# Attention scores from two fp32r products of 128 rows a head, with keys and queries split into high and low parts

## What was changed

Keys: for each head, one tile of 128 rows holds the 64 rows of the high part in the head's own half and the 64 rows of the low part (key minus high) in the other. ScalarE writes the high halves and VectorE the low halves, tile by tile, from panel step 21 on. Queries: for each block and each group of four heads, ScalarE writes the high part into both halves of a query tile, and VectorE writes the low part into the half of the head's rows in a second tile, whose other half is set to zero once for each layer and group. Two fp32r products over 128 rows, one for each query tile, then give a head's scores. Heads are issued one at a time, one at each step. The query splits of later blocks stand in the attention loop. Two selection rounds of block 3 move from the panels before the attention into the attention loop. The normed memory is kept as high beside low in one buffer, so that the other is free for the key tiles.

```diff
@@ -212,6 +212,8 @@
         key_shape = [P, KT, INDEX]
         key_hi = nc.alloc_sbuf_tensor_at("key_hi", key_shape, F32R, offset=arena_at + 14 * S * 4)
         key_lo = nc.alloc_sbuf_tensor_at("key_lo", key_shape, F32R, offset=arena_at + (14 * S + KT * INDEX) * 4)
+        heads_shape = [P, 2, 2, 2, 2 * P]
...
@@ -420,11 +424,14 @@
         selections = {p: (1, range(*r)) for p, r in {6: (0, 1), 7: (1, 3), 8: (3, 7), 9: (7, 11), 10: (11, 15), 11: (15, 16)}.items()}
         selections |= {p: (2, range(*r)) for p, r in {12: (0, 3), 13: (3, 4), 14: (4, 7), 15: (7, 10)}.items()}
         selections |= {p: (2, range(2 * p - 26, 2 * p - 24)) for p in range(18, 21)}
-        selections |= {p: (3, range(*r)) for p, r in {21: (0, 1), 22: (1, 2), 23: (2, 3), 24: (3, 5), 25: (5, 7)}.items()}
+        selections |= {p: (3, range(*r)) for p, r in {21: (0, 1), 22: (1, 2), 23: (2, 3), 24: (3, 4), 25: (4, 5)}.items()}
         mean_step, square_step, root_step = 20, 23, 25
         short_step = 2
         kv_pause = (19, 20)
-        last_selection = {i: n for n, i in enumerate((1, 5, 7, 9, 11, 13, 15, 17, 19), 7)}
+        last_selection = {i: n for n, i in enumerate((1, 3, 5, 7, 9, 11, 13, 15, 17, 19, 20), 5)}
+        key_splits = {first_panel["k"] + 3 + t: t for t in range(4)}
+        query_splits = {first_panel["vv"] + 2 + x: (0, x) for x in range(2)}
+        later_query_splits = {8 * b + 4 * x - 6: (b, x) for b in range(1, NB) for x in range(2)}
 
         def raw_part(n, k):
             part = raw[:, n % 2, 4 * k:4 * k + 4, :] if n in BY_TOKEN else raw[:, n % 2, :, k * P:(k + 1) * P]
...
@@ -476,6 +483,23 @@
         def norm_buffers(r):
 
             return (y_hi, y_lo) if 6 <= r <= 10 else (xn_hi, xn_lo)
+
+        def key_heads(l, hh):
+
+            return cut(normed_for(f"xk{l}")[1], hh)
+
+        def queries_of(b, x):
+
+            v = arena[:, (6 + 2 * x) * T:(8 + 2 * x) * T]
+            return v.rearrange("p (t q) -> p t q", t=2)[:, :, b * P:(b + 1) * P]
+
+        def head_part(x, low, odd, rows):
+
+            return q_heads[rows, x, low, odd, :].rearrange("p (t q) -> p t q", t=2)
+
+        def memory_part(name, low, kt):
+
+            return cut(normed_for(name)[0], kt)[:, low * MEM:(low + 1) * MEM]
 
         def rope_tile(key):
             kind_, t = key
...
@@ -636,15 +660,16 @@
 
             def scores(s):
                 b, hh = steps[s]
-                w = (b + 1) * P
+                w, x, tt = (b + 1) * P, hh // 4, hh // 2 % 2
                 if b == 0:
-                    pe.wait_ge(rope_v.sem, rope_v.at("tile", l, "k", hh // 2))
-                pair_banks = [take(("s", l, s + x), (dsa_v, ("s", l, s + x)), score_in) for x in range(2)]
-                for x in range(2):
-                    o = 64 * x
-                    pe.matmul(pair_banks[x][:, 0:w], cut(qkv, hh // 2)[o:o + 64, b * P:(b + 1) * P],
-                              cut(qkv, 4 + hh // 2)[o:o + 64, 0:w], start=True, stop=True)\
-                      .then_inc(full.sem, full.mark("s", l, s + x))
+                    pe.wait_ge(key_v.sem, key_v.at(l, hh // 2))
+                if hh % 4 == 0:
+                    pe.wait_ge(query_v.sem, query_v.at(l, b, x))
+                bank = take(("s", l, s), (dsa_v, ("s", l, s)), score_in)
+                for low in range(2):
+                    m = pe.matmul(bank[:, 0:w], q_heads[:, x, low, hh % 2, tt * P:(tt + 1) * P], key_heads(l, hh)[:, 0:w],
+                                  start=low == 0, stop=low == 1)
+                m.then_inc(full.sem, full.mark("s", l, s))
 
             def sums(step):
 
@@ -661,7 +686,7 @@
             for i in range(-3, len(steps)):
                 if i == -1:
                     pe.wait_ge(s_free, P0[f"vv{l}"] + 2)
-                if i % 2 and i + 3 < len(steps):
+                if i + 3 < len(steps):
                     scores(i + 3)
                 if i == mean_step:
                     sums(0)
...
@@ -1322,8 +1347,30 @@
 
         def mem_hi(act, l, j):
 
-            act.activation(cut(normed_for(f"xk{l}")[0], j)[:, 0:MEM], cut(memn, j, MEM), ACT.Copy, scale=col("mem_norm_2", 8 * l + j))\
+            act.activation(memory_part(f"xk{l}", 0, j), cut(memn, j, MEM), ACT.Copy, scale=col("mem_norm_2", 8 * l + j))\
                .then_inc(norm_a.sem, norm_a.mark("mem_hi", l, j))
+
+        def key_heads_hi(act, l, t):
+
+            act.wait_ge(rope_v.sem, rope_v.at("tile", l, "k", t))
+            for odd in range(2):
+                rows = slice(64 * odd, 64 * odd + 64)
+                ins = act.activation(key_heads(l, 2 * t + odd)[rows, :], cut(qkv, 4 + t)[rows, :], ACT.Copy)
+            ins.then_inc(key_a.sem, key_a.mark(l, t))
+
+        def query_heads_hi(act, l, b, x):
+
+            if b == 0:
+                act.wait_ge(key_v.sem, key_v.at(l, 2 * x + 1))
+                act.wait_ge(rope_v.sem, rope_v.at("tile", l, "q", 2 * x + 1))
+            else:
+                act.wait_ge(full.sem, full.at("s", l, 8 * b + 4 * x - 5))
+            for other in (1, 0):
+                for odd in range(2):
+                    half = odd ^ other
+                    ins = act.activation(head_part(x, 0, odd, slice(64 * half, 64 * half + 64)),
+                                         queries_of(b, x)[64 * odd:64 * odd + 64], ACT.Copy)
+            ins.then_inc(query_a.sem, query_a.mark(l, b, x))
 
         def dsa_act(act, l, prep, product):
             mixed_, _ = inner_of(f"mwo{l}")
@@ -1390,6 +1437,8 @@
                         act.activation(cut(mixed_, 2 + k), tmp(2 + k), ACT.Copy).then_inc(conv_a.sem, conv_a.mark("hi", l, 2 + k))
                 if i >= 10 and (i - 10) % 8 == 0 and i < 30:
                     out_hi(act, l, (i - 10) // 8)
+                if i in later_query_splits:
+                    query_heads_hi(act, l, *later_query_splits[i])
                 if i == len(steps) - 3:
                     conv_silu(1)
                     for k in range(2):
...
@@ -2041,6 +2090,10 @@
                         n0 = (p - first_products) * PRODUCTS_EACH
                         for x in products[n0:n0 + PRODUCTS_EACH]:
                             tap_product(act, l, *x)
+                    if p in key_splits:
+                        key_heads_hi(act, l, key_splits[p])
+                    if p in query_splits:
+                        query_heads_hi(act, l, *query_splits[p])
                 dsa_act(act, l, prep, product)
                 follow(f"mwo{l}", r + 2, "xa_norm_2", 8 * l)
...
@@ -2186,11 +2239,32 @@
+        def key_heads_lo(dve, l, t, lo_of):
+
+            dve.wait_ge(key_a.sem, key_a.at(l, t))
+            for odd in range(2):
+                rows, others = (slice(64 * x, 64 * x + 64) for x in (odd, 1 - odd))
+                ins = lo_of(key_heads(l, 2 * t + odd)[others, :], cut(qkv, 4 + t)[rows, :], key_heads(l, 2 * t + odd)[rows, :])
+            ins.then_inc(key_v.sem, key_v.mark(l, t))
+
+        def query_heads_lo(dve, l, b, x, lo_of):
+
+            if b == 0:
+                for odd in range(2):
+                    rows = slice(64 - 64 * odd, 128 - 64 * odd)
+                    zeros = ident[rows, 64 * odd:64 * odd + 64]
+                    dve.tensor_copy(q_heads[rows, x, 1, odd, :].rearrange("p (a b) -> p a b", b=64),
+                                    zeros[:, None, :].to_broadcast([64, 4, 64]))
+            dve.wait_ge(query_a.sem, query_a.at(l, b, x))
+            for odd in range(2):
+                rows = slice(64 * odd, 64 * odd + 64)
+                ins = lo_of(head_part(x, 1, odd, rows), queries_of(b, x)[rows], head_part(x, 0, odd, rows))
+            ins.then_inc(query_v.sem, query_v.mark(l, b, x))
 
         def dsa_dve(dve, link, l, lo_of, prep_lo):
 
@@ -2261,6 +2335,8 @@
                     prep_lo(n, n % 2, k)
                 if i in last_selection:
                     select(dve, link, 3, (last_selection[i],))
+                if i in later_query_splits:
+                    query_heads_lo(dve, l, *later_query_splits[i], lo_of)
                 if i >= 10 and (i - 10) % 8 == 0 and i < 30:
                     out_lo((i - 10) // 8)
                 if i == short_step + 1:
...
@@ -3244,6 +3320,10 @@
                         index_scores(dve, link, l, *index_heads[p])
                     for key in rotations.get(p, ()):
                         rope(dve, link, l, key, rope_part)
+                    if p in key_splits:
+                        key_heads_lo(dve, l, key_splits[p], lo_of)
+                    if p in query_splits:
+                        query_heads_lo(dve, l, *query_splits[p], lo_of)
                     if p in selections:
                         select(dve, link, *selections[p])
                 dsa_dve(dve, link, l, lo_of, prep_lo)
```

(19 more changed lines are left out.)

## The program it belongs to

```python
def dsa_attention(q, k, v, q_idx, k_idx, w_idx):
    ...
    def one_block(args):
        qb, qib, wb, tb = args
        ...
        top_val, top_idx = lax.top_k(score, topk)
        k_sel = k[b_ar, top_idx]
        v_sel = v[b_ar, top_idx]
        s = jnp.einsum('bqhd,bqkhd->bqhk', qb, k_sel).astype(jnp.float32) * (dh ** -0.5)
        s = jnp.where(jnp.isfinite(top_val)[:, :, None, :], s, -jnp.inf)
        p = jax.nn.softmax(s, axis=-1).astype(v.dtype)
        return jnp.einsum('bqhk,bqkhd->bqhd', p, v_sel)
```

## Baseline

| | before |
|---|---|
| median of 3 runs, us | 3327.03 |
| the profiled execution's own span, us | 3326.2 |
| TensorE busy, us (share) | 3285.6 (99%) |
| VectorE busy, us (share) | 2270.7 (68%) |
| ScalarE busy, us (share) | 1536.5 (46%) |
| GpSimd busy, us (share) | 252.9 (8%) |
| chain that ended last: share on TensorE | 88% |
| score products, records in both layers | 128 |
| score products, first and last start in the first layer, us | 1565.7 and 1649.8 |

### Profiler output for the unedited kernel

How to read it: one execution, slowest core, us unless ns; L and a number is a source line. 1 busy time by engine, 2 the same in 40 slices (tenths; PEclk the granted TensorE clock), 3 DMA queues, 4 the chain that set the end, 5 groups by cost and what they waited for, 6 DMA issues and landing times.

```text
span 3326.2 us, 46590 instructions
## 1 busy us (share of the span) xinstructions
PE 3285.6 (99%) x17274; PEld 2782.0 (84%) x17274; DVE 2270.7 (68%) x3605; ACT 1536.5 (46%) x2466; POOL 252.9 (8%) x302
## 2 busy tenths in 40 slices
PE   8999999999999999999999999999999999999999
PEld 6878888888998889878888898889887788888897
DVE  5777877567777767678754677467656976457574
ACT  4455434345544444445744444344434565444343
POOL 1000000000000000038200000000000760000000
PEclk9999999999999999999999999999999999999999
DMA  4333333233333333322222333333333222223332
GB/s 147 89 89 89 108 99 92 92 105 102 102 102 92 99 102 102 92 85 81 90 89 64 94 99 99 92 107 101 93 98 96 84 95 77 76 77 98 105 101 77
DMA packets 424784, 314.16 MB, mean 94 GB/s; under 512 B 15433, under 2 KB 421377, under 8 KB 424593
## 3 DMA queue, kind: packets, MB, share of 16 engines
q1 hardware_dynamic: 421264, 301.77, 30.4%
q0 software_dynamic: 2896, 8.49, 0.9%
q10 hardware_dynamic: 432, 1.38, 0.1%
HBM read 309.46 MB, written 2.13 MB: 94 GB/s over the span
## 4 chain that ended last, share of the span: by engine, by line
PE 88%; DVE 4%; issue 3%; POOL 3%; ACT 1%; DMA 0%; SPq 0%; DVEq 0%; POOLq 0%; ACTq 0%
PE G L790 63%; PE B L839 7%; PE G L839 6%; POOL arena L3326 2%; PE G L1051 2%; PE G L1004 1%; PE B L779 1%; PE G L731 1%; PE B L708 1%; PE B L680 1%; PE B L1051 1%; DVE w_lo L2352 1%; PE G L1070 1%; PE B L645 1%; PE G L779 0%
## 5 line engine op out<-in xcount | busy, mean ns | idle before, releaser
L1471 ACT ACTIVATE w_hi<-raw 128x1024 fp32r<-128x1024 f32 x421 | 445.7, 1059 | 868.3 <-PE G L790 792.3
L2352 DVE TENSOR_TENSOR w_lo<-raw,w_hi 128x1024 fp32r<-128x1024 f32 x422 | 522.8, 1239 | 443.2 <-ACT w_hi L1471 434.1
L790 PE MATMUL G<-y_hi,w_hi 128*128 128x512 f32 x1824 | 720.6, 395 | 1.5 <-DVE w_lo L2352 1.4
L790 PE MATMUL G<-y_hi,w_lo 128*128 128x512 f32 x1824 | 710.4, 389 | 0.0
L790 PE MATMUL G<-y_lo,w_hi 128*128 128x512 f32 x1824 | 710.1, 389 | 0.0
L790 PE MATMUL G<-xn_hi,w_hi 128*128 128x512 f32 x1504 | 591.9, 394 | 3.5 <-DVE w_lo L2352 3.5
L790 PE MATMUL G<-xn_hi,w_lo 128*128 128x512 f32 x1504 | 585.7, 389 | 0.0
L790 PE MATMUL G<-xn_lo,w_hi 128*128 128x512 f32 x1504 | 585.4, 389 | 0.0
L790 PEld LDWEIGHTS G<-y_hi,w_hi 128*128 128x128 f32 x1824 | 342.5, 188 | 81.8 <-issue 10.3
L790 PEld LDWEIGHTS G<-y_lo,w_hi 128*128 128x128 f32 x1824 | 342.5, 188 | 73.8 <-issue 4.3
L790 PEld LDWEIGHTS G<-y_hi,w_lo 128*128 128x128 f32 x1824 | 342.4, 188 | 71.9
(11 more groups left out here) (560 smaller groups left out, 5857.4 us busy)
## 6 DMA issues: line engine op xcount, KB each, us to landing
raw<-in_w_in SPq DMA_DIRECT2D x128, 512.0 KB, 4.5
raw<-in_ffn_w_gate SPq DMA_DIRECT2D x88, 512.0 KB, 4.0
raw<-in_ffn_w_up SPq DMA_DIRECT2D x88, 512.0 KB, 5.2
raw<-in_ffn_w_down SPq DMA_DIRECT2D x64, 512.0 KB, 4.0
raw<-in_w_mlp_up SPq DMA_DIRECT2D x32, 512.0 KB, 4.6
raw<-in_w_mlp_down SPq DMA_DIRECT2D x32, 512.0 KB, 4.0
raw<-in_xa_wkv SPq DMA_DIRECT2D x32, 512.0 KB, 4.3
raw<-in_w_out SPq DMA_DIRECT2D x24, 512.0 KB, 4.1
```

The lines of the kernel that those rows point to most:

```text
L790: m = pe.matmul(bank[:, 0:n], a[:, k, kt, :], b[:, kt * S:kt * S + n], start=(kt == tiles[0] and t == 0), stop=(kt == tiles[-1] and t == 2))
L1471: act.activation(weights_part(w_hi, n + 1, k), raw_part(n + 1, k), ACT.Copy).then_inc(s_whi, 1)
L2352: dve.tensor_tensor(weights_part(w_lo, n + 1, k), raw_part(n + 1, k), weights_part(w_hi, n + 1, k).bitcast(F32), ALU.subtract).then_inc(s_ ...
```

## On the chip

New time over old: 1.0057, so slower.

The change makes the kernel slower: 3345.32 us, the median of 4 runs (3343.47 to 3347.06), against 3327.2 us before in the same rounds. The ratio is 1.0057, with a 95% interval from 1.0045 to 1.0069, so about 18 us are lost.

The account below looks back on a forecast made before the run. The prediction took TensorE to bound the kernel and summed 3327 - 4 (products) - 2 (single issue) + 6 (later start and loop splits) to 3327 us, leaning up to 3328 us for the clock; range 3319 to 3339.

Parts of the forecast that it names:

- TensorE bounds the kernel, so only its stream and its waits count: Whole kernel: TensorE is busy 3285.6 of 3326.2 us, so only its own stream, idle time and added waits matter.
- The products save 4 us, single issue 2 us: Attention scores: four fp32r products take 0.9 us against 1.06, saving 4 us overall; issuing heads singly returns 2 us of waits.
- One selection round leaves, the splits come, so the first maximum is 1 to 3 us later: Attention start: VectorE's splits and ScalarE's late query split delay TensorE; with splits inside the loop, 3 us a layer.
- Splits on ScalarE inside the loop cost part of 3 us a layer: First attention stretch: three or four more splits on busy ScalarE partly reach TensorE; with the later start, 3 us a layer.
- The clock falls further in a longer wait: TensorE's clock during longer waits: falls further, so the forecast leans one microsecond up, from 3327 to 3328 us.

## Looking back

### Why the prediction was wrong

**The main cause.** The splits of keys and queries, not the products, set the result. Splitting a tile means writing its high part on ScalarE and its low part on VectorE. Some splits stand in front of the attention and some inside its loop, and both groups cost about as much. With VectorE's part of the early splits left out (low parts of the keys, zero fills, low part of the first queries) the kernel took 3334.03 us instead of 3345.32, 11.3 us less; with the query splits inside the loop cut to 8 of 128 columns on both engines it took 3334.66 us, 10.7 us less; with both it took 3323.54 us, 3.0 us below the kernel before. The loss of 18 us is 22 us of splits, less 3 to 4 us that the rest of the change gains on balance. In TensorE's own terms the 22 us are about 12 us of waits and 10 us of busy time; the latter goes, by the windows of the granted clock, with work at the lower clock behind the waits.

**TensorE bounds the kernel, so only its stream and its waits count.** Right. Its busy time went from 3285.6 to 3286.4 us, its idle time from 40.6 to 57.8 us. The nearly equal busy times hide two changes against each other, a gain in the products and a loss by the clock, both below.

**The products save 4 us, single issue 2 us.** Both terms were too small. The reasoning behind the first did not hold: four fp32r products were to take 0.9 us for a pair over 512 keys, and they took 1.10 us from start to next start where the two fp32 ones took 1.06. The saving lies beside them, in a shorter way from the transposes into the score product (0.36 us instead of 0.54) and out of it. With both counted, a pair of heads costs 0.2 us less at 128 keys and 0.3 us less at 512, which for 32 pairs gives an estimate of 6 to 10 us instead of 4. For single issue, the waits for VectorE's maximum behind the first one of a layer fell from 5.9 to 0.5 us (11.1 less two of 2.61; 3.7 less 1.36 and 1.8), not by 2. With both groups of splits left out or cut (ScalarE's early high parts stayed) the kernel was only 3.0 us faster than before; it still had 10.9 us of new waits in it: for the first exponential, for ScalarE's copies and at the convolution's sums.

**One selection round leaves, the splits come, so the first maximum is 1 to 3 us later.** This is the first step that failed. The maximum ended a wait at 1578.52 us instead of 1571.83, 6.7 us later. The prediction looked at the last panel only and priced a late query split; the backlog is built up over the last four panels. VectorE had 0.83, 1.32, 1.51 and 1.40 us free in front of their weight splits, 5.1 us in all. Into the first three gaps came three key splits of 2.25 us, and the next weight split started 3.4 us late (1564.67 instead of 1561.25). Behind it stand the fourth key split, zero fills of 1.44 us and the first query split of 1.81 us, 5.5 us together, all ahead of the first score product: TensorE waited 6.05 us there, a place the prediction did not look at. Up to the weight split of the last panel 12.2 us were added, 1.4 us of a selection round fell away and 5.1 us were free; that leaves 5.8 us, and the weight split started 6.2 us late (1573.21 instead of 1567.00). The mechanism that it did name, the second query split on ScalarE behind the tap products, is real but hidden: with GpSimd's additions cut, VectorE waited 1.59 us for it, and without the early VectorE work TensorE still waited 1.78 us for the first exponential, which stands behind the same split.

**The size of a split.** The prediction gave the key splits no duration of their own. They took 1116 ns for each head in the kernel after and 686 ns with GpSimd's additions cut to 8 columns. They fall into the stretch in which GpSimd adds convolution taps, and last longer beside it. The kernel before had a row that showed this: in the rotation of the keys, the last of the three operations on 128x512 elements took 1.11 us in that stretch, and 0.73 us once the additions were cut. The Trainium skill says in "SBUF — State Buffer", section "Who interferes with whom", that a VectorE instruction with two SBUF inputs contends with a GpSimd instruction that reads SBUF; the 1116 against 686 ns agree. Not every such instruction was slower, though: the rotation's operation in front of that one has two SBUF inputs as well and took 0.68 us beside the additions and 0.68 without them. What tells the two apart was not tried.

**Splits on ScalarE inside the loop cost part of 3 us a layer.** This is the second step that failed, by size. Cutting them on both engines gave 10.7 us, over 5 us a layer. One takes 1.70 us on ScalarE and there are six a layer. The first stands ahead of the exponential and the copy that TensorE's next output waits for, 1.83 us; waits of this kind came to 7.9 us over both layers, and to 3.4 with the splits cut. VectorE waits for ScalarE's high parts, 19.4 us over the whole kernel, and TensorE waits 2.25 us in each layer for the convolution's sum behind it (0.94 with the splits cut, beside a new wait of 1.04 at the second sum). The rest goes with the clock: with the splits cut TensorE was busy for 2.9 us less with the same work.

**The clock falls further in a longer wait.** Priced at 1 us, and this step failed too. The clock fell hardly further: behind the wait of 6.05 us it was granted at 0.50 and 0.53 from 1572 to 1576, behind the wait of 2.61 us in the kernel before at 0.59 and 0.56 in the same stretch. It fell more often: again behind waits of 1.83 us and of 2.25 us inside the loop, at 0.71 from 1594 to 1598 and at 0.72 from 1636 to 1642, with TensorE busy throughout. From these windows the low clock cost 5.3 us in the first layer instead of 1.7, an estimate. The two kernels with the same TensorE work agree with it: without the splits TensorE was busy for 3276.6 us instead of 3286.4, so of the 21.9 us between their profiled executions 9.8 are busy time and 12.1 idle time. That makes relief uneven: with the key splits cut to 8 columns the waits of 6.05 and 1.36 us became 2.20 and 3.07 us, the clock was at 0.50 (1.2 GHz) from 1576 to 1580 instead of being full again, the first output of the attention came only 0.2 us earlier, and the kernel took 3344.03 us. The Trainium skill has two levels, 1.2 and 2.4 GHz, in "TensorE: Matmul & The Clock Gate", section "What's actually happening"; the stretches at 0.50 and 1.00 agree with that.

**What stays open.** How the 10.7 us in the loop divide between ScalarE's high parts and VectorE's low parts was not tried apart. Pairs instead of single issue with the new products were not run, and neither was the kernel with its two moved selection rounds left in front of the attention, so the gain is not divided between the products, single issue and the rounds. That the 9.8 us of busy time are the clock's is argued from the windows and not isolated.

### What to carry to other kernels

Before adding work to an engine that is off the critical path, add up its free time over the whole stretch up to the next handover, not beside the new instruction alone: here 5.1 us were free and 10.8 net were added. Take the duration from a neighbour that runs beside the same other engines. In a software pipeline, work put in front of the instruction that the bounding engine waits for next costs what exceeds the free time there (here a wait of 6.05 us), and can cost more behind the wait, where the bounding engine works at the lower clock. Where two engines are both late, relieving one alone may give little until the other is relieved too. And compare two forms of a product from a common point before them to a common point behind, not by their own durations: the change-over in front of and behind them held the whole saving here.

### What the runs showed of the hardware

- A VectorE split with two SBUF inputs beside GpSimd's additions took 1116 ns for 64x512 elements and 633 ns for 64x8. With the additions cut to 8 columns the 64x512 one took 686 ns. Cutting such an instruction to a sixty-fourth of its columns saved less than half of its time.
- Not every VectorE instruction with two SBUF inputs was slower beside GpSimd: of two such operations of the rotation on 128x512 elements, one behind the other, one took 0.68 us with the additions and without them, the other 1.11 and 0.73 us.
- Two fp32 products of 64 rows each, on the two halves of the rows, took 1.06 us over 512 columns and 0.43 us over 128, from their start to the next one; four fp32r products over 128 rows for the same two heads took 1.10 us and, at full clock, 0.50 us. But the fp32 pair started 0.18 us later behind the same transposes (0.54 against 0.36 us after four of them, 0.21 against 0.03 after one), and the 256-column product behind it took 0.22 us to its successor instead of 0.12.
- After a wait of 6.05 us TensorE worked for about 4 us at 0.50 to 0.53 of its clock; after a wait of 2.61 us, in the kernel before, it did so for about as long, at 0.56 to 0.59 on average over 1572 to 1576. A long wait and a shorter one cost about the same in clock there. Waits of 1.83 and 2.25 us inside the loop brought such stretches too, and where waits of 2.20 and 3.07 us stood in place of the long one, both were followed by a stretch at 0.50.
- The length of a wait alone did not decide it: behind a wait of 1.78 us for the first exponential the clock was 0.50 from 1576 to 1578 in the kernel without VectorE's early split work, and behind a wait of 1.79 us at the same place it stayed at 1.00 in the kernel with the query splits of the loop cut as well.
